# Reordering gate and gelu units in the second block, with the gating norm's affine on GpSimd

## The diff under test

The weights of the units come in another order: 5 and 6 stay `v`, 7 becomes the first gate unit, 8 and 9 are `u`, 10 to 16 the other gates. The selection parts move from units 6 to 11 to units 5, 6, 7, 9, 10, 11. The gelu polynomial is one VectorE instruction instead of two, and its last product comes behind the unit's selection part. The norm's statistics are taken at unit 8 (before at 7), the normalising on ScalarE is at unit 9 (before at 8), and the gain and bias run on GpSimd, ahead of its second bias load.

```diff
+GELU_AT = (W_V, W_V + 1, W_U, W_U + 1)          # W_V = 5, W_U = 8
+GATE_AT = (7, 10, 11, 12, 13, 14, 15, 16)
+TOP_AT = {5: (0, 0), 6: (0, 1), 7: (0, 2), 9: (1, 0), 10: (1, 1), 11: (1, 2)}
...
 # GpSimd
             bias_load(0)
+            pool.wait_ge(lnv_hat, 1)
+            nc.gpsimd.tensor_tensor(vg, vg, bc(lnv_g, 1, TT), ALU.mult).then_inc(lnv_gain, 1)
+            pool.wait_ge(lnv_gain, 1)
+            nc.gpsimd.tensor_tensor(vg, vg, bc(lnv_b, 1, TT), ALU.add).then_inc(lnv_out, 1)
             for s in range(8):
...
 # ScalarE
-                    nc.scalar.activation(gel_s, gel_s, ACT.Tanh, scale=2.0 * GELU_C).then_inc(gel_th, 1)
+                    nc.scalar.activation(gel_s, gel_s, ACT.Tanh, scale=2.0 * GELU_C * 0.044715).then_inc(gel_th, 1)
...
-                if w == X_LNV:
+                if w == X_LNV + 1:
                     act.wait_ge(lnv_stat, 1)
...
 # VectorE
-                    then(nc.vector.tensor_scalar(gel_s, gel_s, 0.044715, 1.0, ALU.mult, ALU.add))
-                    nc.vector.tensor_tensor(gel_s, gel_s, gel_x, ALU.mult).then_inc(gel_poly, 1)
-                    dst = (vg, ug)[n // 2][:, :, 256 * (n % 2):256 * (n % 2) + 256]
-                    dve.wait_ge(gel_th, n + 1)
-                    nc.vector.scalar_tensor_tensor(out=dst, ...).then_inc(gel_out, 1)
-                if w == W_U:
+                    nc.vector.scalar_tensor_tensor(out=gel_s, in0=gel_s, scalar=1.0 / 0.044715, in1=gel_x, op0=ALU.add, op1=ALU.mult).then_inc(gel_poly, 1)
+                if w == X_LNV:
                     dve.wait_ge(gel_out, 2)
...
-                if w == X_LNV:
-                    dve.wait_ge(lnv_hat, 1)
-                    then(nc.vector.tensor_tensor(vg, vg, bc(lnv_g, 1, TT), ALU.mult))
-                    nc.vector.tensor_tensor(vg, vg, bc(lnv_b, 1, TT), ALU.add).then_inc(lnv_out, 1)
-                if 0 <= w - X_TOP < 6:
-                    top_keys((w - X_TOP) // 3, (w - X_TOP) % 3)
+                if w in TOP_AT:
+                    top_keys(*TOP_AT[w])
+                if w in GELU_AT:
+                    dst = (vg, ug)[n // 2][:, :, 256 * (n % 2):256 * (n % 2) + 256]
+                    dve.wait_ge(gel_th, n + 1)
+                    nc.vector.scalar_tensor_tensor(out=dst, ...).then_inc(gel_out, 1)
```

More of the change, by code:

```diff
@@ L79 @@
 G2 = LAYERS * UNITS
-W_QI, W_K, W_Q, W_V, W_U, W_GA, W_GB, W_PB, W_PA, W_OUT, W_R = 0, 2, 3, 5, 7, 9, 13, 17, 19, 21, 25
+W_QI, W_K, W_Q, W_V, W_U, W_PB, W_PA, W_OUT, W_R = 0, 2, 3, 5, 8, 17, 19, 21, 25
+GELU_AT = (W_V, W_V + 1, W_U, W_U + 1)
+GATE_AT = (7, 10, 11, 12, 13, 14, 15, 16)
+TOP_AT = {5: (0, 0), 6: (0, 1), 7: (0, 2), 9: (1, 0), 10: (1, 1), 11: (1, 2)}
 K_COLS = KV_RANK + 64 + 8
@@ L90 @@
 PROJ_BANKS = ((5, 6), (7, 4))
-X_IX, X_TOP, X_QL, X_LNV, X_SP, X_YB, X_S = 4, 6, 8, 8, 10, 11, 11
+X_IX, X_QL, X_LNV, X_SP, X_YB, X_S = 4, 8, 8, 10, 11, 11
 def raw_inc(u):
@@ L260, in build @@
         ix_done, ix_rel, ix_sum, sel_ready, bm_ready = [sem(x) for x in ("ix_done", "ix_rel", "ix_sum", "sel_ready", "bm_ready")]
-        gel_poly, gel_th, gel_out, lnv_stat, lnv_hat, lnv_out = [sem(x) for x in (
-            "gel_poly", "gel_th", "gel_out", "lnv_stat", "lnv_hat", "lnv_out")]
+        gel_poly, gel_th, gel_out, lnv_stat, lnv_hat, lnv_gain, lnv_out = [sem(x) for x in (
+            "gel_poly", "gel_th", "gel_out", "lnv_stat", "lnv_hat", "lnv_gain", "lnv_out")]
         sp_done, sp_out, ybT_done, yb_hi, yb_lo = [sem(x) for x in ("sp_done", "sp_out", "ybT_done", "yb_hi", "yb_lo")]
@@ L498, in _ @@
             load2(W_K, w2[:, :, O_KI:O_KI + 72], KC, K_COLS, KV_RANK, 72)
-            for w0, o, n in ((W_Q, O_Q, 2), (W_V, O_V, 2), (W_U, O_U, 2), (W_GA, O_GA, 4), (W_GB, O_GB, 4)):
-                for j in range(n):
-                    load2(w0 + j, w2[:, :, o + 256 * j:o + 256 * (j + 1)], KC, 256)
+            col_of = {W_Q + j: O_Q + 256 * j for j in range(2)}
+            col_of.update({w: o for w, o in zip(GELU_AT, (O_V, O_V + 256, O_U, O_U + 256))})
+            col_of.update({w: O_GA + 256 * g for g, w in enumerate(GATE_AT)})
+            for w in range(W_Q, W_PB):
+                load2(w, w2[:, :, col_of[w]:col_of[w] + 256], KC, 256)
             for w0, name in ((W_PB, "w_proj_b_2"), (W_PA, "w_proj_a_2")):
@@ L871, in _ @@
                     nc.scalar.activation(q2T[:, 2 * (w - W_Q):2 * (w - W_Q) + 2, :], two, ACT.Copy).then_inc(ev2, 1)
-                elif w < W_GA:
-                    n = w - W_V
+                elif w in GELU_AT:
+                    n = GELU_AT.index(w)
                     if n >= 1:
@@ L878, in _ @@
                     act.wait_ge(gel_poly, n + 1)
-                    nc.scalar.activation(gel_s, gel_s, ACT.Tanh, scale=2.0 * GELU_C).then_inc(gel_th, 1)
+                    nc.scalar.activation(gel_s, gel_s, ACT.Tanh, scale=2.0 * GELU_C * 0.044715).then_inc(gel_th, 1)
                 else:
-                    g = 2 * (w - W_GA)
+                    g = 2 * GATE_AT.index(w)
                     nc.scalar.activation(gT[:, g:g + 2, :], two, ACT.Tanh, scale=0.5).then_inc(ev2, 1)
@@ L1341, in _ @@
                 split2(G2 + w + 2, W_COLS.get(w + 2, UCOLS))
-                if W_V <= w < W_GA:
-                    n = w - W_V
+                if w in GELU_AT:
+                    n = GELU_AT.index(w)
                     dve.wait_ge(ev2, w + 1)
-                    then(nc.vector.tensor_scalar(gel_s, gel_s, 0.044715, 1.0, ALU.mult, ALU.add))
-                    nc.vector.tensor_tensor(gel_s, gel_s, gel_x, ALU.mult).then_inc(gel_poly, 1)
-                    dst = (vg, ug)[n // 2][:, :, 256 * (n % 2):256 * (n % 2) + 256]
-                    dve.wait_ge(gel_th, n + 1)
-                    nc.vector.scalar_tensor_tensor(out=dst, in0=gel_s.rearrange("p (a c) -> p a c", a=TT), scalar=1.0,
-                                                   in1=gel_x.rearrange("p (a c) -> p a c", a=TT), op0=ALU.add, op1=ALU.mult).then_inc(gel_out, 1)
-                if w == W_U:
+                    nc.vector.scalar_tensor_tensor(out=gel_s, in0=gel_s, scalar=1.0 / 0.044715, in1=gel_x, op0=ALU.add, op1=ALU.mult).then_inc(gel_poly, 1)
+                if w == X_LNV:
                     dve.wait_ge(gel_out, 2)
@@ L1361, in _ @@
                     nc.vector.scalar_tensor_tensor(out=nmr[:], in0=mv[:, :, 0], scalar=-1.0, in1=nw[:, 1, 0:TT], op0=ALU.mult, op1=ALU.mult).then_inc(lnv_stat, 1)
-                if w == X_LNV:
-                    dve.wait_ge(lnv_hat, 1)
-                    then(nc.vector.tensor_tensor(vg, vg, bc(lnv_g, 1, TT), ALU.mult))
-                    nc.vector.tensor_tensor(vg, vg, bc(lnv_b, 1, TT), ALU.add).then_inc(lnv_out, 1)
-                if 0 <= w - X_TOP < 6:
-                    top_keys((w - X_TOP) // 3, (w - X_TOP) % 3)
+                if w in TOP_AT:
+                    top_keys(*TOP_AT[w])
+                if w in GELU_AT:
+                    dst = (vg, ug)[n // 2][:, :, 256 * (n % 2):256 * (n % 2) + 256]
+                    dve.wait_ge(gel_th, n + 1)
+                    nc.vector.scalar_tensor_tensor(out=dst, in0=gel_s.rearrange("p (a c) -> p a c", a=TT), scalar=1.0,
+                                                   in1=gel_x.rearrange("p (a c) -> p a c", a=TT), op0=ALU.add, op1=ALU.mult).then_inc(gel_out, 1)
                 if w == X_SP:
@@ L1844, in _ @@
                     last.then_inc(unit_done, 1)
-                elif W_V <= w < W_GA:
+                elif w in GELU_AT:
                     natural(u, UB + w % 3, xT, lambda: small(w, 0))
```

## The program it belongs to

```python
proj = h @ w_in[l]
q, ckv, qi, ki, wi, u, v, ga, gb = jnp.split(proj, splits, axis=-1)
o_lat = sparse_attention(q_lat, q_idx, w_idx, c_kv, ki, rel_bias)   # top 64 keys per query
# chunked_gmlp:
u = jax.nn.gelu(u)
v = layer_norm_2(jax.nn.gelu(v), ln_g, ln_b)
s = jnp.einsum('gij,bcjge->bcige', ws, vc) + jnp.transpose(b_s)[None, None, :, :, None]
y_b = (u * s.reshape(B, T, GMLP_WIDTH)) @ w_proj_b[l]
merged = jax.nn.sigmoid(ga) * y_a + jax.nn.sigmoid(gb) * y_b
x = x + merged @ w_out[l]
# then a mixture of 32 experts and a last rms norm
```

## Where the time went without the edit

| what | value |
|---|---|
| time, median of 3 | 1439.31 us (1437.79 to 1439.59) |
| profiled execution | 1438.97 us, span 1437.2 us |
| TensorE busy | 1326.4 us (92%) |
| VectorE busy | 882.1 us (61%) |
| ScalarE busy | 599.6 us (42%) |
| GpSimd busy | 33.1 us (2%) |
| chain that ended last | PE 64%, DVE 26%, ACT 5% |
| PE waits, 950 to 1100 us | 6.0 us for ScalarE's latent queries, 4.1 us for probabilities, 2.7 us for a gate, 1.4 us for the spatial result |

### Profiler output for the unedited kernel

One profiled execution on the slowest core, in us unless ns is written; L12 is line 12 of the kernel. 1 busy time (PEld: TensorE's weight loads), 2 busy tenths in 40 slices (PEclk: granted clock), 3 DMA queues, 4 the chain that ended last, 5 costly groups with the idle time before them and its releaser, 6 DMA issues.

```text
span 1437.2 us, 22986 instructions
## 1 busy us (share of the span) xinstructions
PE 1326.4 (92%) x9406; PEld 1152.1 (80%) x9406; DVE 882.1 (61%) x1410; ACT 599.6 (42%) x957; POOL 33.1 (2%) x51
## 2 busy tenths in 40 slices
PE   7999989799999899998989999879889859999995
PEld 6999889698898799987979998778778746666563
DVE  3999867765555699985875545656874652222223
ACT  4346663444444434666435444435354322212211
POOL 1000000000000000000000000020040000000000
PEclk9999999999999999999999999979899969999998
DMA  9754435375555364443546555464346629999980
GB/s 291 251 177 145 142 88 160 132 231 189 175 185 194 124 226 150 148 134 100 172 147 199 197 179 199 143 193 147 105 145 225 226 117 377 415 419 419 415 355 31
DMA packets 172582, 289.96 MB, mean 202 GB/s; under 512 B 10324, under 2 KB 143076, under 8 KB 160204
## 3 DMA queue, kind: packets, MB, share of 16 engines
q1 hardware_dynamic: 169580, 281.55, 56.2%
q0 software_dynamic: 2752, 7.07, 1.7%
q10 hardware_dynamic: 160, 0.08, 0.0%
HBM read 287.61 MB, written 3.16 MB: 202 GB/s over the span
## 4 chain that ended last, share of the span: by engine, by line
PE 64%; DVE 26%; ACT 5%; issue 3%; DMA 1%; DVEq 0%; SPq 0%; ACTq 0%; POOL 0%
PE ps L1568 15%; PE ps L1569 14%; PE ps L1570 14%; DVE w_lo L995 8%; PE ps L1961 8%; DVE cvh L1113 5%; PE ps L1983 4%; ACT w_hi L630 3%; PE ps L1945 2%; PE ps L1992 2%; DVE nm L1071 1%; DVE x_nat L1044 1%; DVE gT L1036 1%; DVE ro L1105 1%; DVE ro L1101 1%
## 5 line engine op out<-in xcount | busy, mean ns | idle before, releaser
L995 DVE TENSOR_TENSOR w_lo<-raw,w_hi 128x2048 fp32r<-128x2048 f32 (+1 forms) x170 | 378.5, 2226 | 176.1 <-ACT w_hi L630 175.9
L630 ACT ACTIVATE w_hi<-raw 128x2048 fp32r<-128x2048 f32 (+1 forms) x170 | 316.8, 1864 | 265.7 <-PE ps L1570 259.4
L1568 PE MATMUL ps<-xT_hi,w_lo 128*128 128x256 f32 (+1 forms) x1224 | 356.7, 291 | 9.3 <-DVE xT_lo L1013 7.1
L1569 PE MATMUL ps<-xT_lo,w_hi 128*128 128x256 f32 (+1 forms) x1224 | 349.6, 286 | 0.0
L1570 PE MATMUL ps<-xT_hi,w_hi 128*128 128x256 f32 (+1 forms) x1224 | 349.2, 285 | 0.0
L1568 PEld LDWEIGHTS ps<-xT_hi,w_lo 128*128 128x128 f32 (+1 forms) x1224 | 237.1, 194 | 20.7 <-issue 11.7
L1569 PEld LDWEIGHTS ps<-xT_lo,w_hi 128*128 128x128 f32 (+1 forms) x1224 | 237.4, 194 | 0.5
L1570 PEld LDWEIGHTS ps<-xT_hi,w_hi 128*128 128x128 f32 (+1 forms) x1224 | 237.0, 194 | 0.2
L1568 PE MATMUL ps<-w_hi,xT_lo 128*128 128x256 f32 (+2 forms) x560 | 171.2, 306 | 2.0 <-DVE w_lo L995 1.7
L1569 PE MATMUL ps<-w_lo,xT_hi 128*128 128x256 f32 (+2 forms) x560 | 168.4, 301 | 0.0
L1570 PE MATMUL ps<-w_hi,xT_hi 128*128 128x256 f32 (+2 forms) x560 | 168.4, 301 | 0.0
(11 more groups left out here) (367 smaller groups left out, 1893.3 us busy)
## 6 DMA issues: line engine op xcount, KB each, us to landing
raw<-in_w_in SPq DMA_DIRECT2D x72, 1024.0 KB, 5.1
raw<-in_w_ff SPq DMA_DIRECT2D x64, 1024.0 KB, 5.2
raw<-in_w_gate SPq DMA_DIRECT2D x10, 1024.0 KB, 7.4
raw<-in_w_up SPq DMA_DIRECT2D x10, 1024.0 KB, 8.9
w_exp<-in_w_down SPq DMA_DIRECT2D x10, 1024.0 KB, 9.9
raw<-in_w_o SPq DMA_DIRECT2D x8, 1024.0 KB, 4.9
w_exp<-in_w_gate SPq DMA_DIRECT2D x8, 1024.0 KB, 9.1
raw<-in_w_down SPq DMA_DIRECT2D x8, 1024.0 KB, 10.3
```

Source lines behind the costliest of these rows:

```text
L630: nc.scalar.activation(w_hi[:, u % SPLIT, 0:n], raw[:, u % RAW, 0:n], ACT.Copy).then_inc(hi_done, 1)
L995: nc.vector.tensor_tensor(w_lo[:, u % SPLIT, 0:n], raw[:, u % RAW, 0:n], w_hi[:, u % SPLIT, 0:n].bitcast(F32), ALU.subtract).then_inc(spli ...
L1568: nc.tensor.matmul(out_, left[1], right[0], start=start, stop=False)
L1569: nc.tensor.matmul(out_, left[0], right[1], start=False, stop=False)
```

## On the chip

Run time stayed within half a per cent, down by 0.29%.

| | before | after |
|---|---|---|
| median, 20 runs each | 1439.32 us | 1434.68 us |
| ratio, 95% interval | | 0.9971 (0.9961 to 0.9981) |
| profiled execution | 1438.97 us, span 1437.2 us | 1435.74 us, span 1434.0 us |

A forecast was written before the change was run, and what follows sets the result against it. The prediction took VectorE as the limit before 1060 us. Gains of 2.3, 3.1 and perhaps 2 us made 7.4 us; less 3 us back, the net 4.4 us gave 1434.9 us, range 1431.0 to 1439.0 us.

The forecast's parts named there:

- VectorE sets the pace: Between 1010 and 1035 us VectorE was taken as the limit, busy 21.61 of 25 us against TensorE's 19.47.
- Two gelu units at 1.15 us, 2.3 us: Gelu units on VectorE: each loses a 0.45 us polynomial pass and a 0.70 us tanh wait; two of four counted.
- 3.1 us for the affine and its wait off VectorE: Gating norm on VectorE: a 0.72 us wait for normalised values and two affine passes of 2.40 us go.
- 3 us back: Around TensorE's tenth unit: 3 us lost, as the affine on GpSimd follows a later normalising and TensorE waits for it.
- 7 to 9 us: Two 128x1024 affine passes on GpSimd, estimated at some 7 to 9 us with VectorE weight splits in between.
- my clean 5.2 us: Two 128x1024 affine passes on GpSimd, estimated at 5.2 us when no split interferes.
- Perhaps 2 us: First selection part, moved a unit forward into VectorE's idle time, claimed worth perhaps 2 us more.
- The later normalising counted as a cost: Normalising one unit later, ahead of GpSimd's affine, was counted within the 3 us that comes back.
- TensorE's new wait: After its tenth unit TensorE waits for the spatial product, first scores half a unit later; 3 us taken back.
- From 1060 us on the gain should arrive nearly whole: VectorE time saved before 1060 us should arrive later nearly whole, if TensorE meets no new wait.
- my net of 4.4 us: Whole kernel: 7.4 us gained less 3 us given back, a net gain of 4.4 us, to 1434.9 us.
- what the change gave: VectorE's savings before 1060 us: 5.4 us from gelu units and affine, plus 2 us for earlier selection, together 7.4 us.

## Looking back

### Why the total was right and several terms were not

**The main cause.** The change is 4.64 us faster (1439.32 to 1434.68 us) because TensorE no longer stands 6.0 us for ScalarE's latent-query copies in units 8 and 9, and runs units 9 and 10 at a granted clock of 1.00 instead of 0.78 and 0.71; a new wait of TensorE for the gating norm's affine, 6.8 us, takes about half of that back. A unit's mark is here ScalarE's start on the high part of that unit's weights, which waits for TensorE to be done with the unit two before it. From unit 7's mark to unit 14's the time fell from 68.82 to 64.15 us, 4.67 us: TensorE is idle 2.06 us less (9.43 against 11.49 us) and busy 2.61 us less (54.72 against 57.33 us, at a mean granted clock of 0.94 against 0.91). VectorE comes to the spatial product 6.39 us sooner.

It takes several pieces together. Taken out of the kernel after one at a time, they cost in this stretch:

| put back alone | stretch, us | loss, us | of it TensorE idle | of it TensorE busy |
|---|---|---|---|---|
| selection parts a unit later | 67.28 | 3.13 | 3.01 | 0.12 |
| old order of the units, with statistics and normalising a unit earlier | 66.37 | 2.22 | 1.43 | 0.79 |
| statistics and normalising a unit earlier | 65.82 | 1.67 | -0.69 | 2.36 |
| waiting for the tanh | 64.91 | 0.76 | 0.88 | -0.12 |
| polynomial in two instructions | 64.72 | 0.57 | 0.88 | -0.31 |
| affine on VectorE | 64.30 | 0.15 | 0.01 | 0.14 |

The losses add up to 8.50 us, more than the gain: the second row has the third's change in it, and the pieces lean on each other. The new order alone left the stretch at 68.79 us, and order with the earlier selection at 69.67 us.

VectorE's lateness reaches TensorE in two ways. The first is a chain: TensorE's next latent query waits for ScalarE's copy, the copy stands behind the tanh (and one copy behind the normalising too), the tanh waits for VectorE's polynomial, and the polynomial stands behind whatever VectorE did before. Before the change, with the new order alone, with order and selection alone, and with the old order or the earlier statistics put back, TensorE stood 3.1 to 6.6 us so in unit 9, and that unit took over 12 us instead of 7.4 us. The second is the affine behind the statistics: with the selection parts a unit later no wait for a copy came back, but the wait for the affine grew from 6.8 to 9.8 us.

**"VectorE sets the pace": right, but not the whole of it.** It is busy 23.09 of 25 us between 1010 and 1035 us after the change as well. What I did not price was the 6.0 us that TensorE waited for ScalarE, although the table of the profile before had it. That wait was VectorE's lateness, handed on by ScalarE, which stood idle 5.01 and 5.28 us for VectorE's polynomial ahead of the tanh and so of the copies. Nor did I price the order of the units, which bears on it. Undone together with the earlier statistics it cost 2.22 us, where the earlier statistics alone cost 1.67 us; no run undid the order by itself.

**Two gelu units at 1.15 us, 2.3 us: too large.** The single polynomial instruction measured 0.57 us and the hidden tanh 0.76 us, 1.33 us added up, each undone by itself in all four gelu units. In unit 8 the tanh runs beside the norm's statistics, not beside a part of the selection.

**3.1 us for the affine and its wait off VectorE, 3 us back: the two nearly cancelled, but not for my reason.** With the two passes on VectorE again, and the normalising left where the change put it, the stretch is 64.30 us against 64.15 us, so their place is worth 0.15 us, and TensorE's wait for the affine is 6.8 us on either engine. I expected GpSimd's passes to be held by splits and to take 7 to 9 us. They took 2.36 and 2.67 us, 5.11 us from start to end, close to my clean 5.2 us. It was VectorE's split that waited: 4.42 us instead of 2.29 us, which gives back most of the 2.4 us that the passes had taken there. The Trainium skill, page "SBUF — State Buffer", section "Who interferes with whom", says that a VectorE instruction with two inputs in SBUF and a GpSimd instruction that reads SBUF exclude each other, and that the one that issues first goes through. The trace after the change agrees: GpSimd's second pass started at 1030.21 us, the split at 1030.60 us, and the split ended at 1035.02 us, 2.14 us behind the end of the pass. The Trainium skill, page "Perfetto Trace Analysis", section "Optimizing Scalar/DVE Operations", warns that moving work between these two engines might not help; the 0.15 us bear that out.

**"Perhaps 2 us" for the first selection part a unit earlier: too small, and it was the largest piece.** Putting the first three parts a unit later again cost 3.13 us of the 4.67 us in the stretch, and the kernel then took 1439.74 us, a ratio of 1.0002 (0.9986 to 1.0018) to the kernel before.

**The later normalising counted as a cost: wrong in sign.** I put it among what comes back. With statistics and normalising a unit earlier the kernel took 1437.51 us, and the stretch 1.67 us more. TensorE then no longer waits for the affine, but waits 4.3 us for a latent query, since the statistics stand ahead of unit 8's polynomial on VectorE and the normalising ahead of the copy on ScalarE. Its idle time is even 0.69 us smaller; the loss is busy time at a lower clock, 0.73 in unit 10.

**TensorE's new wait: foreseen, and larger.** I named a wait behind the tenth unit, with 3 us given back. The lead over the kernel before was 9.48 us at unit 12's mark and 4.67 us at unit 14's, so 4.81 us went. With the affine left out the stretch was 60.09 us: the affine costs 4.06 us there, and 3.25 us one unit later.

**From 1060 us on the gain should arrive nearly whole: right.** 4.67 us at unit 14's mark, 4.64 us in the medians. So my net of 4.4 us hit by luck, by errors that cancelled: what the change gave was sized too small (7.4 us against a lead of 9.48 us), and so was what it took back (3 us against 4.81 us).

What stays open is what each piece would be worth at an even clock; the table splits its loss into idle and busy time, but no run held the waits still and moved the clock.

### What to carry to other kernels

Look at what stands behind a waiting instruction in an engine's program: a tanh that waited 5 us for VectorE cost little itself, but the small copy behind it held TensorE. Put work that nobody waits for early, in units where the engine idles anyway, and keep it from standing ahead of an instruction that another engine needs; and test such pieces by taking them out of the finished change, since alone they may show nothing, as the new order did here. Before moving an elementwise pass to GpSimd, see what VectorE runs beside it: here a split with two inputs gave the saved time back.

### What the runs showed that was not expected

- The stall of TensorE costs twice. After its wait of 6.75 us the 16 matmuls of the spatial product took 421 ns each instead of 275 ns, and 3.78 us from start to end where they took 2.05 us with the affine left out. Over whole units the clock shows it as well. Before the change, units 9 and 10 (stretch and length, then busy us and instructions of PE, PEld, DVE, ACT and POOL, granted clock, DMA share, GB/s):

```profile
1013.66:1026.24 12.58, 9.48 (x57) 8.19 (x56) 10.44 (x30) 5.89 (x9) 0.00 (x0) 0.78 0.37 113
1026.24:1034.37 8.13, 8.13 (x52) 8.13 (x52) 7.68 (x19) 2.39 (x3) 2.64 (x1) 0.71 0.19 45
```

After it, units 9, 10 and 11:

```profile
1013.38:1020.78 7.40, 7.40 (x59) 6.47 (x58) 6.28 (x16) 4.49 (x8) 0.00 (x0) 1.00 0.65 199
1020.78:1027.59 6.81, 5.40 (x46) 5.20 (x44) 6.40 (x17) 4.94 (x7) 0.00 (x0) 1.00 0.43 126
1027.59:1043.18 15.59, 10.25 (x71) 10.25 (x72) 13.99 (x30) 3.26 (x7) 9.21 (x6) 0.78 0.44 128
```

  Unit 10 waited for nothing before the change, was busy 8.13 of 8.13 us, and ran at a mean clock of 0.71, between the two levels of 1.2 and 2.4 GHz, behind the unit in which TensorE had stood. After the change the clock stays at 1.00 through both units and falls in unit 11, where the wait now is.
- Recorded starts half a microsecond apart do not tell which of a VectorE split and a GpSimd pass goes through first. In the kernel before, the split at 1059.04 us took its usual 2.29 us and a GpSimd pass with a start 0.52 us later took 2.91 us. With the new order and the earlier selection alone, the same pair had starts 0.51 us apart in the same order, but the split took 3.97 us and the pass 1.30 us, and the unit took 14.15 us instead of 10.93 us.
- A gain in one profile can be hidden by drift elsewhere: the two profiled executions differ by 2.70 us ahead of the change, the other way. Marks inside the stretch gave losses down to half a microsecond where the intervals of the whole time are some 3 to 5 us wide. They come from one execution of each kernel; from unit 4's mark to unit 7's, ahead of what the pieces act on, all eleven took 21.67 to 21.69 us.
